# One short core instead of two, float32 products of u_b on it, and a longer ring of weight places on the long cores

## The chip, the cores and the metric

The kernel runs on the 8 NeuronCores of one Trainium2 chip at once. No core talks to another; the time is that of the slowest core, in microseconds. The number that counts is the median over runs.

## What is computed

The reference is one layer of a hybrid decoder for 512 prompt rows and 8 sample sequences of 8 new rows, each row 2048 wide. Cut to what matters:

```
proj = x @ w_in                    # u_a, gate_a, u_b, gate_b, m_a, m_b
# branch A: causal means over 2, 4, 8, 16 rows of u_a, a product with pool_w, times silu(gate_a)
# branch B: xc = conv over 4 rows of u_b (needs the 3 rows before)
r, i = sigmoid(xc @ lru_wa + ..), sigmoid(xc @ lru_wx + ..)      # 16 diagonal blocks of 128
h[t] = a[t] * h[t-1] + sqrt(1 - a[t]**2) * i * xc                # a[t] from r; needs all rows before
y_b  = h * silu(gate_b)
merged = sigmoid(m_a) * (y_a @ w_proj_a) + sigmoid(m_b) * (y_b @ w_proj_b)
y = layernorm(ALPHA * x + merged @ w_out)
```

Only the recurrence in `h` reaches back over all rows. The last rows of u_a and u_b and the last `h` are outputs too. All data is float32.

## The kernel before

**Who does what.** Each core owns 64 prompt rows. The recurrence needs every row before them, and rather than pass `h` between cores each core computes u_b again for a whole stream of rows. There are two roles. Six long cores (`LONG`) stream 512 rows (448 of history, padded with zeros for the early ones, and 64 of their own). Two short cores (`SHORT`) stream 160: 64 of history, 64 of their own, and 4 sample sequences of 8. Everything but u_b, the convolution and the recurrence is done for a core's own rows alone (64 on a long core, 96 on a short one), but with all the weights, so every core reads all weight blocks from HBM.

**Blocks.** A weight block is 128 x 1024 float32, 512 KB (0.524 MB). There are 32 u_b blocks, two for each of 16 tiles of 128 channels, and 208 row blocks for the other products. `Plan` writes one order of steps for TensorE: for every u_b tile 8 ticks, and behind ticks 3 and 7 (`ROW_BATCH` = 4) a burst of about 5 row blocks.

**Places.** The blocks go through a ring of places in SBUF: `UB_RAW` = 2 for u_b, `ROW_RAW` = 12 for row blocks and for the eight pieces of history of x (`x_hist`). SP issues every transfer in the order of `Plan.blocks` (L461 x_hist, L463 u_b, L465 rows), and before each it waits until TensorE has used the block that lay in the place. So a u_b block whose place isn't free holds back all row blocks behind it. When the first half of the last u_b tile is done, part of the split x is dead, and 12 further places (`tail_raw`) lie over it; the row blocks from there on, 47 of them, go there, next into the u_b places, then into the ring again. The last 32 of the 47 are `w_out`'s.

**Two ways to multiply.** Float32 products straight from the raw block (L556 for u_a, L561 for the rest on a long core). Or split ones: ScalarE copies the block rounded to `hi` (L639), VectorE writes `lo = raw - hi` (L784, in the place of the raw block), and TensorE makes three products in the rounded type, hi x hi, hi x lo, lo x hi (L496 to L498 for u_b, with the block as the stationary operand and the rows of x moving; L548, L549, L552 for rows, with 512 columns of the block moving). Both roles split u_b and x; the short role also splits the row blocks that multiply x. The gates of the recurrence are L508 to L510, the turns between layouts L592, L594 and L608, the pooling product L573. L561 on a long core puts the two halves of a block side by side into the array, as its own rows fill only 64 columns.

**Start and end.** Before the role is known, TensorE makes `WARM_UP` = 3 products of zeros (L1152). ScalarE and VectorE begin the layer's small parameters (L732, L799) before their first split. At the end the layer norm of the last rows (L909, L967 to L1027) and the stores stand behind the last block of `w_out`.

Of the kernel before, what the change touches and what calls it, by code (L numbers as in the profile page):

```python
# [23 lines left out]
P = 128  # L24
# [4 lines left out]
CORES = 8  # L29
# [8 lines left out]
LOOK = HIST + 1  # L38
# [11 lines left out]
WARM_UP = 3  # L50


UB_RAW, ROW_RAW, UB_HI, AHEAD = 2, 12, 2, 6
ROW_BATCH = 4
# [42 lines left out]
class Plan:  # L97
# [3 lines left out]
    def __init__(self, r):  # L101
        self.r = r
        self.steps, self.blocks, self.units, self.turns = [], [], [], []
        self.mixing, self.mix_in = None, {}
        self.at, self.due, self.todo, self.tick_end = {}, [], [], []
        for unit in FIRST + BETWEEN:
            self.unit(unit)
        done = 0
        ticks, blocks = DT * UB_TICKS - ROWS_FROM, sum(s[0] == "row" for s in self.todo) - LEFT
        for n in range(DT):  # L110
            for t in range(UB_TICKS):
                if t % (UB_TICKS // UB_PARTS) == 0:
                    self.block(("u_b", n, t * UB_PARTS // UB_TICKS))
                if n == 0:
# [24 lines left out]
        self.ranks()  # L139
        self.follow()  # L140
# [50 lines left out]
    def ranks(self):  # L191
# [11 lines left out]
        self.is_split = [b[0] in ("u_b", "x_hist") or b[0] == "row" and b[1] in self.r.split_kinds for b in self.blocks]  # L203
        split_rows = [j for j, b in enumerate(self.blocks) if b[0] == "row" and self.is_split[j]]
        self.hi, self.hi_before = self.places(("u_b",), {"u_b": range(UB_HI)})
        for k, j in enumerate(split_rows):
            self.hi[j] = UB_HI + k % self.r.row_hi
            self.hi_before[j] = split_rows[k - self.r.row_hi] if k >= self.r.row_hi else None
        ub, rows = list(range(UB_RAW)), list(range(UB_RAW, UB_RAW + ROW_RAW))
# [4 lines left out]
        places = list(range(UB_RAW + ROW_RAW, UB_RAW + ROW_RAW + self.r.tail_raw))  # L214
# [14 lines left out]
        made = {j: begins[ub_blocks[k - 1]] if k else 0 for k, j in enumerate(ub_blocks)}  # L229
# [54 lines left out]
class Role:  # L284


    def __init__(self, name, hist, samples, halves, split_kinds, row_hi, tail_raw):
        self.name, self.hist, self.samples, self.halves = name, hist, samples, halves
        self.split_kinds, self.row_hi, self.tail_raw = split_kinds, row_hi, tail_raw
# [5 lines left out]
        self.tail_early = DT // 2 * 2 * self.u // HALF  # L295
# [13 lines left out]
def inputs_of(r):  # L309

    s = {"x_own": (P, DT, r.xo), "x_hist": (HIST_PARTS, P, DT // HIST_PARTS * r.older), "x_rows": (r.tok, D),
         "keep": (P, r.starts), "mean": (r.xo, GROUPS, r.tok), "pick": (8, 8, r.tok)}
    if r.samples:
# [18 lines left out]
def allocate(nc, ctx, r, shared):  # L332

    b = dict(shared)
    b["hi"] = put(nc, ctx, r.name, "hi", [P, UB_HI + r.row_hi, HALF], F32R)
# [16 lines left out]
    for name, shape, dt in (  # L352
            ("small_raw", [P, 2 * P], F32), ("small_hi", [P, 2 * P], F32R), ("small_lo", [P, 2 * P], F32R),
            ("ya_s", [P, PT, r.tok], F32), ("yb_s", [P, DT, r.tok], F32), ("x_own", [P, DT, r.xo], F32),
            ("silu_a", [r.tok, PW], F32), ("val", [r.tok, 2, PANEL], F32), ("low", [r.tok, PANEL], F32), ("gate_tok", [r.tok, PANEL], F32),
            ("silu_bt", [P, 8, r.tok], F32), ("l_work", [P, DT], F32),
            ("params", [P, PARAMS], F32), ("bias_ri", [P, 2 * DT], F32), ("neg_c2", [P, DT], F32), ("pos_c4", [P, DT], F32),
            ("pool_half", [P, PT], F32), ("ident", [r.tok, r.tok], F32), ("keep", [P, r.starts], F32),
            ("pick", [8, 8, r.tok], F32), ("bias", [8, PANEL], F32),
            ("conv_rows", [P, DT, r.conv_rows], F32), ("h_rows", [P, DT, r.h_rows], F32),  # L360
            ("conv_ext", [P, r.cext], F32), ("conv_x", [P, r.xe], F32), ("decay", [P, r.xe], F32), ("half", [P, r.xe], F32), ("root", [P, r.xe], F32),
            ("gx", [P, r.xe], F32)):
        b[name] = put(nc, ctx, r.name, name, shape, dt)
# [6 lines left out]
    if r.samples:  # L370
# [3 lines left out]
           [("x_s", [P, DT, 2 * r.u], F32R)],  # L374
# [29 lines left out]
def place(plan, j, first, tail):  # L404

    k = plan.raw[j] - UB_RAW - ROW_RAW
    return first[:, plan.raw[j], :] if k < 0 else tail[:, k, :]
# [28 lines left out]
WARM_SLOT = UB_RAW + ROW_RAW - 1  # L436


def sync_program(sp, nc, r, b, plan, s, io, landed):
# [5 lines left out]
    for j, block in enumerate(plan.blocks):  # L445
# [3 lines left out]
        if own_piece(block) is not None:  # L449
            x_own(own_piece(block))  # L450
        if plan.raw[j] == WARM_SLOT and plan.raw_count[j] == 1:
            sp.wait_ge(s.warm, 1)
            sp.wait_ge(s.table_loaded, 1)
# [26 lines left out]
def tensor_program(pe, nc, r, b, plan, s, ps, landed):  # L480
# [37 lines left out]
    def row(u, kind, p, h):  # L518
# [20 lines left out]
        for a in range(2):  # L539
# [3 lines left out]
            if plan.is_split[j]:  # L543
                rows = slice(r.older if kind == "u_a" else r.hist, r.u)
                x_hi, x_lo = b.x_s[:, k, rows], b.x_s[:, k, r.u:][:, rows]
# [12 lines left out]
            x = b.x_own[:, k, LOOK:] if kind in TANH else {"proj_a": b.ya_s, "proj_b": b.yb_s, "out": b.m_s}[kind][:, k, :]  # L558
# [59 lines left out]
def scalar_program(act, nc, r, b, plan, s, ps, io, landed):  # L618
# [22 lines left out]
    def x_own(part):  # L641
        k = own_tiles(part)
        act.wait_ge(x_own_landed(s)[part], 16)
        act.activation(b.x_s[:, k, r.older:r.u], b.x_own[:, k, :], ACT.Copy).then_inc(s.x_hi, 1)
# [86 lines left out]
    act.wait_ge(s.param_step, 1)  # L731
    act.activation(b.softplus[1], b.softplus[0], ACT.Exp, scale=-1.0).then_inc(s.param_exp, 1)  # L732
    do = {"small_load": small_load, "small_hi": small_hi, "copy_ub": copy_ub, "conv_split": conv_split, "gate_tanh": gate_tanh, "decay_parts": decay_parts,
          "sum": sum_, "use": use, "take": take}
    for i in range(len(plan.behind)):
# [3 lines left out]
        if i == plan.at["u_b", 0, UB_TICKS - 1]:  # L739
# [18 lines left out]
def vector_program(dve, nc, r, b, plan, s, ps):  # L758
# [27 lines left out]
    def x_own(part):  # L786
        k = own_tiles(part)
        dve.wait_ge(s.x_hi, part + 1)
        dve.tensor_tensor(b.x_s[:, k, r.u + r.older:], b.x_own[:, k, :], f32(b.x_s[:, k, r.older:r.u]), ALU.subtract).then_inc(s.x_lo, 1)
# [209 lines left out]
    params_exp()  # L999
    do = {"conv": conv, "conv_split": conv_split, "gated": gated, "less": less, "root": root, "decay": decay, "drive": drive, "scan": scan,  # L1000
          "y_b": y_b, "sum": sum_, "use": use, "mix_use": mix_use, "take": take}
    for i in range(len(plan.behind)):
# [3 lines left out]
        if i == plan.at["u_b", 1, 2]:  # L1006
# [23 lines left out]
def pool_program(pool, nc, r, b, plan, s, io):  # L1030
# [33 lines left out]
    def take(t):  # L1064
# [5 lines left out]
        pool.dma_start(state[0:HIST, :], b.ua_tok[LOOK + OWN - HIST:LOOK + OWN, :]).then_inc(s.pool_stored, 16)  # L1070
        for a in range(r.samples):
            first, new = HIST * (1 + a), LOOK + OWN + a * NEW
# [38 lines left out]
def build(nc, io):  # L1111
    plans = [Plan(r) for r in ROLES]
    with ExitStack() as ctx:
        role_sb = ctx.enter_context(nc.sbuf_tensor("role_sb", [1, 1], I32))

        with ExitStack() as one:
            raw = put(nc, one, "all", "raw", [P, UB_RAW + ROW_RAW, HALF])
        shared = {"raw": raw, "lo": put(nc, ctx, "all", "lo", [P, UB_RAW + ROW_RAW, HALF], F32R),
                  "hi": None}
        buffers = []  # L1120
        for r in ROLES:
            with ExitStack() as one:
                buffers.append(allocate(nc, one, r, shared))
        ps = ctx.enter_context(nc.psum_tensor("ps", [P, 8, 512], F32))
        s = namedtuple("Semaphores", SEMAPHORES)(*(ctx.enter_context(nc.semaphore(n)) for n in SEMAPHORES))
        landed = [ctx.enter_context(nc.semaphore(f"landed{i}")) for i in range(UB_RAW + ROW_RAW + max(r.tail_raw for r in ROLES))]
# [144 lines left out]
```

## Time and profile before

| | us |
|---|---|
| median of 3 runs (lowest to highest) | 498.25 (497.83 to 498.62) |
| the profiled execution, its own time | 497.53 |
| its slowest core, core 1, from first to last instruction | 495.7 |
| core 1: TensorE, VectorE, ScalarE busy | 448.5, 234.2, 188.2 |
| the other long cores (0, 2, 3, 4, 5) | 492.6, 491.7, 494.8, 494.7, 495.3 |
| the short cores (6, 7) | 493.4, 487.7 |

Cores 0 to 5 are long, 6 and 7 short. Core 1 moves 135.99 MB at a mean of 274 GB/s; the highest that a slice of a fortieth of its span shows is 343 GB/s. Busy shares are means over a span whose stages have different limits, so each stage must be read by itself: a start in which TensorE waits for weights, a long middle, and a tail after the last u_b tile. A busy TensorE in the profile is one that has work in it; how fast it is going is the distance from one start to the next. A float32 product leaves two records, a rounded one leaves one.

### The profile page before, as it was taken

How to read it: one execution, taken by the hardware profiler on the slowest of the kernel's cores; microseconds unless marked ns; L12 is line 12 of the kernel's file. 1: busy time of each engine (PE TensorE's matmuls, PEld its weight loads, DVE VectorE, ACT ScalarE, POOL GpSimd, SP SyncE). 2: the span in 40 equal slices, each digit the busy share in tenths (PEclk: the TensorE clock that was granted, in tenths of full speed). 3: DMA queues.
4: the chain of work that ended last, by engine and by line, in shares of the span. 5: the costliest groups of instructions: out<-in, count | busy, mean ns of one | idle time of the engine just before them, and what ended most of it. 6: DMA issues, size and time to landing. Idle time of an engine off the chain costs nothing.

```text
span 495.7 us, 5107 instructions; the slowest of 8 cores (487.7 to 495.7 us)
## 1 busy us (share of the span) xinstructions
PE 448.5 (90%) x1790; PEld 236.1 (48%) x1790; DVE 234.2 (47%) x365; ACT 188.2 (38%) x256; POOL 24.9 (5%) x60
## 2 busy tenths in 40 slices
PE   4797899999999999999999999999999998695750
PEld 1563555565655545656565545555545552131110
DVE  2622544262756352545464654446253638731225
ACT  3621340615363533454535263536163538210000
POOL 0010100100000000000000000000000000010002
PEclk8799999999999999999999999999999998897995
DMA  6999967968797976697989888879769999999952
GB/s 183 322 343 323 331 243 254 294 189 294 261 313 224 297 238 209 231 328 253 338 258 291 276 303 260 272 257 336 263 214 298 295 342 341 316 323 300 324 190 48
DMA packets 39923, 135.99 MB, mean 274 GB/s; under 512 B 4739, under 2 KB 7539, under 8 KB 39570
## 3 DMA queue, kind: packets, MB, share of 16 engines
q1 hardware_dynamic: 36610, 130.56, 80.0%
q10 hardware_dynamic: 2944, 3.35, 2.2%
q0 software_dynamic: 336, 1.67, 1.4%
q8 instruction: 17, 0.28, 0.2%
q14 instruction: 16, 0.13, 0.1%
HBM read 134.95 MB, written 0.62 MB: 273 GB/s over the span
## 4 chain that ended last, share of the span: by engine, by line
PE 74%; DMA 15%; DVE 5%; ACT 2%; issue 1%; SPq 1%; POOL 0%; ACTq 0%; DVEq 0%
PE ps L561 28%; PE ps L496 12%; PE ps L497 11%; PE ps L498 11%; DMA sb_all_raw<-ub_w 6%; PE ps L556 5%; DMA sb_long_tail_raw<-row_w 5%; DMA sb_all_raw<-row_w 4%; PE ps L516 2%; PE ps L508 1%; PE ps L509 1%; PE ps L510 1%; DVE sb_long_z L1027 1%; DVE sb_long_z L1026 1%; PE ps L573 1%
## 5 line engine op out<-in xcount | busy, mean ns | idle before, releaser
L496 PE MATMUL ps<-sb_long_x_s,sb_long_hi 128*128 128x512 f32 x256 | 106.5, 416 | 11.2 <-DVE sb_long_x_s L784 8.4
L561 PE MATMUL ps<-sb_all_raw,sb_long_x_own 128*64 128x512 f32 x448 | 111.5, 600 | 0.0
L497 PE MATMUL ps<-sb_long_x_s,sb_long_hi 128*128 128x512 f32 x256 | 102.4, 400 | 0.0
L498 PE MATMUL ps<-sb_long_x_s,sb_all_lo 128*128 128x512 f32 x256 | 102.2, 399 | 0.0
L784 DVE TENSOR_TENSOR sb_all_lo<-sb_all_raw,sb_long_hi 128x1024 fp32r<-128x1024 f32 x32 | 39.1, 1223 | 70.9 <-ACT sb_long_hi L639 70.9
L496 PEld LDWEIGHTS ps<-sb_long_x_s,sb_long_hi 128*128 128x128 f32 x256 | 48.8, 191 | 45.2 <-issue 20.0
L561 PEld LDWEIGHTS ps<-sb_all_raw,sb_long_x_own 128*64 128x64 f32 x448 | 31.8, 136 | 63.5 <-issue 63.1
L701 ACT ACTIVATE sb_long_low<-ps 64x512 f32<-64x512 f32 x30 | 17.8, 594 | 105.2 <-PE ps L561 105.2
L639 ACT ACTIVATE sb_long_hi<-sb_all_raw 128x1024 fp32r<-128x1024 f32 x32 | 33.8, 1057 | 55.3 <-DMA sb_all_raw<-ub_w 55.3
L498 PEld LDWEIGHTS ps<-sb_long_x_s,sb_all_lo 128*128 128x128 f32 x256 | 48.9, 191 | 11.9
L497 PEld LDWEIGHTS ps<-sb_long_x_s,sb_long_hi 128*128 128x128 f32 x256 | 48.9, 191 | 10.8 <-issue 0.5
L936 DVE TENSOR_TENSOR sb_long_val<-ps,sb_long_low 64x512 f32<-64x512 f32 x26 | 17.7, 682 | 70.9 <-ACT sb_long_low L701 70.9
L655 ACT ACTIVATE sb_long_small_hi<-sb_long_small_raw 128x256 fp32r<-128x256 f32 x16 | 6.6, 415 | 92.9 <-PE ps L510 92.9
L833 DVE SCALAR_TENSOR_TENSOR sb_long_conv_x<-sb_long_conv_ext,sb_long_params,sb_long_conv_x 128x512 f32<-128x512 f32 x48 | 36.1, 752 | 1.7
L1034 POOL TENSOR_TENSOR sb_long_small_lo<-sb_long_small_raw,sb_long_small_hi 128x256 fp32r<-128x256 f32 x16 | 12.9, 807 | 342.5 <-ACT sb_long_small_hi L655 342.5
L556 PE MATMUL ps<-sb_all_raw,sb_long_x_own 128*80 128x512 f32 x64 | 28.3, 593 | 0.8 <-DMA sb_all_raw<-row_w 0.8
L561 PE MATMUL ps<-sb_all_raw,sb_long_m_s 128*64 128x512 f32 x80 | 19.8, 604 | 3.4 <-DMA sb_all_raw<-row_w 3.2
L693 ACT ACT_TABLE_LOAD x16 | 20.5, 1283 | 0.3
L561 PE MATMUL ps<-sb_long_tail_raw,sb_long_m_s 128*64 128x512 f32 x48 | 14.2, 726 | 7.1 <-DMA sb_long_tail_raw<-row_w 7.1
L889 DVE TENSOR_TENSOR_SCAN sb_long_root<-sb_long_decay,sb_long_gx 128x512 f32<-128x512 f32 x16 | 19.6, 1225 | 0.5
L909 DVE SCALAR_TENSOR_TENSOR sb_long_val<-sb_long_z,ps 64x512 f32<-64x512 f32 x4 | 2.7, 680 | 35.8 <-PE ps L561 35.8
L561 PE MATMUL ps<-sb_all_raw,sb_long_yb_s 128*64 128x512 f32 x80 | 18.2, 597 | 0.0
(107 smaller groups left out, 412.1 us busy)
## 6 DMA issues: line engine op xcount, KB each, us to landing
sb_all_raw<-row_w SPq DMA_DIRECT2D x184, 512.0 KB, 8.5
sb_all_raw<-ub_w SPq DMA_DIRECT2D x32, 512.0 KB, 5.0
sb_long_tail_raw<-row_w SPq DMA_DIRECT2D x24, 512.0 KB, 18.1
sb_all_raw<-long_x_hist SPq DMA_DIRECT2D x8, 432.0 KB, 11.4
sb_long_small_raw<-lru_w ACTq DMA_DIRECT2D x16, 128.0 KB, 5.1
sb_long_pool_w<-pool_w ACTq DMA_DIRECT2D x1, 1024.0 KB, 11.4
sb_long_x_own<-long_x_own SPq DMA_DIRECT2D x4, 160.0 KB, 10.1
sb_long_z<-long_x_rows POOLq DMA_DIRECT2D x1, 512.0 KB, 9.7
```

The costliest lines, as they stand in the source:

```text
L496: pe.matmul(out, hi, b.x_s[:, k, 0:r.u], start=k == 0, stop=False)
L497: pe.matmul(out, hi, b.x_s[:, k, r.u:], start=False, stop=False)
L498: ins = pe.matmul(out, lo, b.x_s[:, k, 0:r.u], start=False, stop=k == DT - 1)
L556: ins = pe.matmul(bank[0:r.xo], b.x_own[:, k, :], w, start=first and a == 0, stop=last and a == 1)
L561: ins = pe.matmul(out, x, w, start=begin, stop=end)
L639: act.activation(dst, src, ACT.Copy).then_inc(s.hi_ready, 1)
L693: act.activation(b.root[:, :], b.half[:, :], ACT.Sqrt, scale=0.25).then_inc(s.root_ready, 1)
L701: act.activation(b.low[:, :], ps[OWN:P, BANK_ROW[u % 2], :], ACT.Copy).then_inc(s.row_low, 1)
L784: dve.tensor_tensor(dst, src, f32(hi), ALU.subtract).then_inc(s.dve_lo, 1)
L833: ins = dve.scalar_tensor_tensor(out=b.conv_x[:, :], in0=b.conv_ext[:, k:k + X], scalar=col(CONV_W + k * DT), in1=b.conv_x[:, :], op0=ALU. ...
L889: dve.tensor_tensor_scan(b.root[:, :], b.decay[:, :], b.gx[:, :], 0.0, ALU.mult, ALU.add).then_inc(s.h_ready, 1)
L936: dve.tensor_tensor(b.val[:, u % 2, :], src, b.low[:, :], ALU.add).then_inc(s.row_val, 1)
```

## The change

The roles are cut anew. One core is short; it takes prompt rows 0 to 63, with nothing before them, and all 8 sample sequences: 128 rows, all of them its own. Seven cores are long. The short role no longer splits u_b: it multiplies raw blocks with raw x in float32. It has no history and so no `x_hist`. Its splits of x cover all 128 rows, and its row blocks are split as before. The long role gets 3 u_b places instead of 2 and 14 row places instead of 12, with the same 12 tail places; its order of steps is the same, `batch` = 4. The short role gets 3 and 12, and 3 tail places instead of 5. `WARM_UP` is 6. The work on the small parameters moves from ahead of the first split to behind ticks 3 (VectorE) and 4 (ScalarE) of the first u_b tile. The rest of the diff carries the sizes through and gives the cores their rows.

```diff
-WARM_UP = 3
-UB_RAW, ROW_RAW, UB_HI, AHEAD = 2, 12, 2, 6
-ROW_BATCH = 4
+WARM_UP = 6
+UB_RAW, UB_HI, AHEAD = 3, 2, 6
...
-                if tick >= 0 and t % ROW_BATCH == ROW_BATCH - 1:
+                if tick >= 0 and t % every == every - 1:
...
-        ub, rows = list(range(UB_RAW)), list(range(UB_RAW, UB_RAW + ROW_RAW))
+        ub, rows = list(range(UB_RAW)), list(range(UB_RAW, self.r.ring))
...
+        self.ring = UB_RAW + row_raw
         self.main = hist + OWN
         self.tok = OWN + samples * NEW
         self.u = hist + self.tok
-        self.xo = LOOK + self.tok
+        self.xo = look + self.tok
...
-LONG = Role("long", SEQ - OWN, 0, True, (), 0, 12)
-SHORT = Role("short", OWN, 4, False, ON_X, 7, 5)
+LONG = Role("long", SEQ - OWN, HIST + 1, 0, True, False, (), 0, 14, 12, UB_TICKS // 2)
+SHORT = Role("short", 0, 0, 8, False, True, ON_X, 7, 12, 3, UB_TICKS // 2)
...
     def u_b(n, t):
         j = plan.at["block", "u_b", n, t * UB_PARTS // UB_TICKS]
+        if r.raw_ub:
+            pe.wait_ge(landed[plan.raw[j]], 16 * plan.raw_count[j])
+            if n == 0:
+                pe.wait_ge(x_own_landed(s)[t * OWN_PARTS // UB_TICKS], 16)
+            if n >= 2 and t == 0:
+                pe.wait_ge(s.ub_copied, n - 1)
+            for k in range(t * UB_K, (t + 1) * UB_K):
+                c = k % (DT // UB_PARTS)
+                ins = pe.matmul(ps[:, BANK_UB[n % 2], 0:r.u], raw_block(b, plan, j)[:, c * P:(c + 1) * P], b.x_own[:, k, :], start=k == 0, stop=k == DT - 1)
+            return ins
...
     small_load(0)
-    act.wait_ge(s.param_step, 1)
-    act.activation(b.softplus[1], b.softplus[0], ACT.Exp, scale=-1.0).then_inc(s.param_exp, 1)
...
+        if i == plan.at["u_b", 0, 4]:
+            act.wait_ge(s.param_step, 1)
+            act.activation(b.softplus[1], b.softplus[0], ACT.Exp, scale=-1.0).then_inc(s.param_exp, 1)
...
     dve.memset(b.conv_ext[:, 0:CH], 0.0).then_inc(s.pads_zero, 1)
-    params_exp()
...
+        if i == plan.at["u_b", 0, 3]:
+            params_exp()
...
-    shorts = SEQ // OWN - (CORES - 2)
+    shorts = 8 // SHORT.samples
     longs = CORES - shorts
```

## Rows read from the trace of the kernel before

**Rows 1.** span and granted clock of every core, of eight

```profile
core 1: 495.7 us, clock 0.964
...
core 6: 493.4 us, clock 0.953
core 7: 487.7 us, clock 0.953
```

**Rows 2.** core 1 by stretches; last columns PEclk, DMA share, GB/s

```profile
12.50:62.50 50.00, 42.52 (x151) 25.65 (x152) 21.23 (x38) 16.42 (x23) 3.04 (x4) 0.93 0.99 330
62.50:368.00 305.50, 305.50 (x1244) 169.66 (x1243) 150.03 (x229) 133.53 (x177) 13.23 (x37) 1.00 0.82 271
368.00:372.00 4.00, 4.00 (x20) 2.17 (x20) 2.48 (x4) 0.63 (x1) 0.00 (x0) 1.00 0.00 1
372.00:392.00 20.00, 20.00 (x90) 11.97 (x86) 9.30 (x14) 9.97 (x14) 1.05 (x3) 1.00 0.99 299
392.00:478.00 86.00, 69.24 (x281) 24.36 (x280) 39.06 (x62) 21.89 (x33) 4.27 (x10) 0.92 0.99 323
```

**Rows 3.** chain of core 1, its start: start us, us, what

```profile
29.70 16.07 DMA sb_all_raw<-ub_w
...
45.79 1.06 ACT sb_long_hi L639
...
55.46 0.50 PE ps L508
```

**Rows 4.** order of time, core 1, SP queue: start us, us

```profile
370.20 0.33 SPq L463 DMA_DIRECT2D sb_all_raw<-ub_w  x1
370.58 3.57 SPq L465 DMA_DIRECT2D sb_all_raw<-row_w  x5
380.43 0.33 SPq L463 DMA_DIRECT2D sb_all_raw<-ub_w  x1
380.81 5.80 SPq L465 DMA_DIRECT2D sb_all_raw<-row_w  x7
392.06 12.68 SPq L465 DMA_DIRECT2D sb_long_tail_raw<-row_w  x12
...
448.04 14.42 SPq L465 DMA_DIRECT2D sb_all_raw<-row_w  x9
```

**Rows 5.** end of the chain of core 1

```profile
461.06 18.10 DMA sb_all_raw<-row_w
479.30 1.09 PE ps L561 x4
```

**Rows 6.** order of time, core 1, TensorE

```profile
381.73 4.51 PE L561 MATMUL ps<-sb_all_raw,sb_long_yb_s 128*64 128x512 f32 x20
...
435.43 1.94 PE L561 MATMUL ps<-sb_all_raw,sb_long_m_s 128*64 128x512 f32 x8
```

**Rows 7.** groups of TensorE on core 7, a short core

```profile
L496 PE MATMUL ps<-sb_short_x_s,sb_short_hi 128*128 128x160 f32 x256 | 73.9, 289 | 11.7 <-DVE sb_short_x_s L784 11.7
```

**Rows 8.** order of time, core 7, TensorE

```profile
87.27 0.46 PE L592 MATMUL ps<-sb_short_mean,sb_short_ua_tok 112*128 112x96 f32 x2
87.66 0.46 PE L594 MATMUL ps<-sb_short_mean_hist,sb_short_pool_hist 60*128 60x96 f32 x2
...
379.85 0.28 PE L498 MATMUL ps<-sb_short_x_s,sb_all_lo 128*128 128x160 f32 x1
379.96 0.28 PE L508 MATMUL ps<-sb_short_conv_x_hi,sb_short_small_hi 128*128 128x172 f32 x1
```

**Rows 9.** chain of core 6: four float32 products of 256 moving columns

```profile
138.32 1.73 PE ps L573 x8
```

**Rows 10.** chain of core 1: four float32 products of 64 moving columns

```profile
108.55 0.84 PE ps L592 x8
```

**Rows 11.** order of time, core 7, its start

```profile
7.64 0.36 SPq L443 DMA_DIRECT2D sb_short_x_own<-short_x_own  x1
...
17.53 0.47 PE L496 MATMUL ps<-sb_short_x_s,sb_short_hi 128*128 128x160 f32 x1 [11.65 <-DVE sb_short_x_s L784]
```

More of the change, by code:

```diff
@@ L113, in __init__ @@
                     self.block(("u_b", n, t * UB_PARTS // UB_TICKS))
-                if n == 0:
+                if n == 0 and r.older:
                     self.block(("x_hist", t))
@@ L202, in ranks @@
         self.done = {j: k + 1 for k, j in enumerate(order)}
-        self.is_split = [b[0] in ("u_b", "x_hist") or b[0] == "row" and b[1] in self.r.split_kinds for b in self.blocks]
+        self.is_split = [b[0] == "u_b" and not self.r.raw_ub or b[0] == "x_hist" or b[0] == "row" and b[1] in self.r.split_kinds for b in self.blocks]
         split_rows = [j for j, b in enumerate(self.blocks) if b[0] == "row" and self.is_split[j]]
-        self.hi, self.hi_before = self.places(("u_b",), {"u_b": range(UB_HI)})
+        ub_hi = 0 if self.r.raw_ub else UB_HI
+        self.hi, self.hi_before = ({}, {}) if self.r.raw_ub else self.places(("u_b",), {"u_b": range(UB_HI)})
         for k, j in enumerate(split_rows):
-            self.hi[j] = UB_HI + k % self.r.row_hi
+            self.hi[j] = ub_hi + k % self.r.row_hi
             self.hi_before[j] = split_rows[k - self.r.row_hi] if k >= self.r.row_hi else None
-        ub, rows = list(range(UB_RAW)), list(range(UB_RAW, UB_RAW + ROW_RAW))
+        ub, rows = list(range(UB_RAW)), list(range(UB_RAW, self.r.ring))
         raw, before = self.places(("u_b", "row", "x_hist"), {"u_b": ub, "row": rows, "x_hist": rows})
@@ L213, in ranks @@
         k = rows.index(raw[tail])
-        places = list(range(UB_RAW + ROW_RAW, UB_RAW + ROW_RAW + self.r.tail_raw))
+        places = list(range(self.r.ring, self.r.ring + self.r.tail_raw))
+        if split_rows:
+            last_ub = max(last_ub, split_rows[-1], key=lambda j: last[j])
         every, latest = places + ub + rows[k:] + rows[:k], {}
@@ L329, in put, with allocate @@
     return stack.enter_context(nc.sbuf_tensor(f"sb_{prefix}_{name}", shape, dt))
-def allocate(nc, ctx, r, shared):
-    b = dict(shared)
-    b["hi"] = put(nc, ctx, r.name, "hi", [P, UB_HI + r.row_hi, HALF], F32R)
+def allocate(nc, ctx, r, raw):
+    b = {"raw": raw}
+    b["lo"] = put(nc, ctx, r.name, "lo", [P, r.ring, HALF], F32R)
+    b["hi"] = put(nc, ctx, r.name, "hi", [P, (0 if r.raw_ub else UB_HI) + r.row_hi, HALF], F32R)
     def region(name, *groups):
@@ L404, in place @@
 def place(plan, j, first, tail):
-    k = plan.raw[j] - UB_RAW - ROW_RAW
+    k = plan.raw[j] - plan.r.ring
     return first[:, plan.raw[j], :] if k < 0 else tail[:, k, :]
@@ L435 @@
 FIRST_STREAMED = 1
-WARM_SLOT = UB_RAW + ROW_RAW - 1
+WARM_SLOT = UB_RAW + 11
 def sync_program(sp, nc, r, b, plan, s, io, landed):
@@ L450, in sync_program @@
             x_own(own_piece(block))
+        if not r.older and block == ("u_b", 0, 1):
+            for part in range(OWN_PARTS):
+                x_own(part)
         if plan.raw[j] == WARM_SLOT and plan.raw_count[j] == 1:
@@ L730, in scalar_program @@
     small_load(0)
-    act.wait_ge(s.param_step, 1)
-    act.activation(b.softplus[1], b.softplus[0], ACT.Exp, scale=-1.0).then_inc(s.param_exp, 1)
+    own_steps = [plan.at["u_b", 0, part] for part in range(OWN_PARTS)]
     do = {"small_load": small_load, "small_hi": small_hi, "copy_ub": copy_ub, "conv_split": conv_split, "gate_tanh": gate_tanh, "decay_parts": decay_parts,
@@ L738, in scalar_program @@
                 split(j)
-        if i == plan.at["u_b", 0, UB_TICKS - 1]:
+        if not r.older and i in own_steps:
+            x_own(own_steps.index(i))
+        if i == plan.at["u_b", 0, 4]:
+            act.wait_ge(s.param_step, 1)
+            act.activation(b.softplus[1], b.softplus[0], ACT.Exp, scale=-1.0).then_inc(s.param_exp, 1)
+        elif i == plan.at["u_b", 0, UB_TICKS - 1]:
             act.dma_start(b.mean[:, :, :], io[r.name + "_mean"]).then_inc(s.pool_landed, 16)
@@ L998, in vector_program @@
     dve.memset(b.conv_ext[:, 0:CH], 0.0).then_inc(s.pads_zero, 1)
-    params_exp()
+    own_steps = [plan.at["u_b", 0, part] for part in range(OWN_PARTS)]
     do = {"conv": conv, "conv_split": conv_split, "gated": gated, "less": less, "root": root, "decay": decay, "drive": drive, "scan": scan,
@@ L1005, in vector_program @@
                 split(j)
-        if i == plan.at["u_b", 1, 2]:
+        if not r.older and i in own_steps:
+            x_own(own_steps.index(i))
+        if i == plan.at["u_b", 0, 3]:
+            params_exp()
+        elif i == plan.at["u_b", 1, 2]:
             params_rest()
@@ L1116, in build @@
         with ExitStack() as one:
-            raw = put(nc, one, "all", "raw", [P, UB_RAW + ROW_RAW, HALF])
-        shared = {"raw": raw, "lo": put(nc, ctx, "all", "lo", [P, UB_RAW + ROW_RAW, HALF], F32R),
-                  "hi": None}
+            raw = put(nc, one, "all", "raw", [P, max(r.ring for r in ROLES), HALF])
         buffers = []
@@ L1122, in build @@
             with ExitStack() as one:
-                buffers.append(allocate(nc, one, r, shared))
+                buffers.append(allocate(nc, one, r, raw))
         ps = ctx.enter_context(nc.psum_tensor("ps", [P, 8, 512], F32))
         s = namedtuple("Semaphores", SEMAPHORES)(*(ctx.enter_context(nc.semaphore(n)) for n in SEMAPHORES))
-        landed = [ctx.enter_context(nc.semaphore(f"landed{i}")) for i in range(UB_RAW + ROW_RAW + max(r.tail_raw for r in ROLES))]
+        landed = [ctx.enter_context(nc.semaphore(f"landed{i}")) for i in range(max(r.ring + r.tail_raw for r in ROLES))]
         block = ctx.enter_context(nc.Block())
@@ L1231 @@
             for t in range(OWN):
-                mean[LOOK + t + 1 - w:LOOK + t + 1, g, t] = f(1) / f(min(first + t + 1, w))
+                mean[max(r.look + t + 1 - w, 0):r.look + t + 1, g, t] = f(1) / f(min(first + t + 1, w))
             for n in range(r.samples):
@@ L1235 @@
                     at = OWN + n * NEW
[L1236 removed]
+                    mean[r.look + at + max(t + 1 - w, 0):r.look + at + t + 1, g, at + t] = f(1) / f(w)
                     mean_hist[HIST * n + min(HIST + t + 1 - w, HIST):HIST * (n + 1), g, at + t] = f(1) / f(w)
[L1238 to L1240 removed]
+            mean[r.look + np.arange(r.tok), g, np.arange(r.tok)] -= 1
+        mine = {"x_own": x[:, :, r.older:], "x_rows": stream[r.hist:], "pick": pick, "mean": mean, "keep": np.broadcast_to(keep, (P, r.starts))}
+        if r.older:
+            mine |= {"x_hist": x[:, :, :r.older].reshape(P, HIST_PARTS, -1).transpose(1, 0, 2)}
         if r.samples:
```

37 lines of the change are left out of this document (17 added, 20 removed).

## The prediction

> **What bounds it now.** I read the view of all cores first: the long core 1 is the slowest with 495.7 us, and the two short cores, 493.4 and 487.7, lie close behind [rows 1]. The change touches both roles, so each needs its own sum, and the slower one counts. Next I cut core 1 into stretches. The reader is to see three regimes [rows 2]. From 12.5 to 62.5 us the DMA engines are busy 0.99 of the time at 330 GB/s and TensorE isn't full: transfers bound it. From 62.5 to 392 us TensorE is busy without a gap and the DMA share is 0.82 up to 368; from 368 to 372 us nothing moves at all (1 GB/s), the ring is full and waits for TensorE. From 392 to 478 us the DMA is full again, 0.99 at 323 GB/s, and TensorE is busy only 69.2 of 86 us.
>
> The chain of waits says what ends the start: a u_b block issued at 29.70 lands 16 us later, its splits and the convolution behind it lead to the gates at 55.46 [rows 3], and from there TensorE never stops until the tail. The order of SP's issues shows the stretch before the tail [rows 4]: a u_b block at 370.20 with 5 row blocks, one at 380.43 with 7, then from 392.06 four groups of 12, 14, 12 and 9 blocks, 47 in all (the first and the last of the four stand there). At the end, the last block waits 18.10 us for its transfer and only one group of products and the layer norm follow [rows 5]. So 478 us is when the last byte lands, and the core ends 18 us after it.
>
> **Long cores, the middle.** Their steps on TensorE are unchanged, and they fill 62.5 to 392 us. Nothing there gets shorter. What changes is how far SP may run ahead. One block is 0.524 MB, 1.62 us at the tail's 323 GB/s.
>
> What is left to move at 392.06 now: the 14 transfers issued from 370.20 on are 7.34 MB [rows 4], the engines moved 20 x 0.299 = 5.98 MB from 372 to 392 us [rows 2], so 1.36 MB, 2.6 blocks, are still in the queue. Then 47 row blocks, and 3 blocks' worth of x, gamma and beta, which GpSimd's queue brings in the tail (512 KB each). Together 52.6 blocks, 27.6 MB; 86 us at 323 GB/s are 27.8 MB, so the sum closes.
>
> What will be left: two more row places mean that 2 of the 47 are issued ahead, 45 stay. And the order changes. The u_b block that SP issued at 380.43 had to wait for the second half of the tile before; with three places its place came free a half tile earlier, so it and the rows behind it aren't held back. Row places come free as TensorE uses rows, 5 in the burst before 370 to 375 us and 5 in the burst from 381.73 to 386.24 [rows 6]. That makes 10 row blocks and one u_b block from 370 to 392 us, 5.77 MB, less than the 5.98 MB that were moved in that time. I take it that the queue is empty at 392. The price of that is a fresh start: between the issue at 370.20 and the first bytes lie about 2 us [rows 2, 4]. So 48 blocks, 25.2 MB, at 323 GB/s are 77.9 us, and 392.06 + 2 + 77.9 = 472.0 us, where it was 478: 6.0 us less.
>
> Bounds: if the queue drains less than I think (2.6 blocks left as before) only the two places count, 3.2 us; without the fresh start and with nothing left it is 4.6 blocks, 7.5 us. Does another thing then end last? The products of `w_out` begin at 435.43 (8 records are two blocks), and a burst of 20 records, five blocks, runs 4.51 us [rows 6], 0.90 a block. 32 blocks are 28.8 us, so TensorE could be done at 464, 8 us before the new landing. The DMA stays the bound, and the gain passes whole to the end.
>
> **Long cores, the start.** The transfers stand in one queue in the same order as before, with the same bytes ahead of the u_b block that lands at 45.76 [rows 3], and the queue was never empty after 12.5 us. A third u_b place lets SP issue it earlier, into a queue that has the same work ahead of it: 0, and I take bounds of 1 us either way. The parameters on VectorE and ScalarE move behind ticks 3 and 4: under 1 us of work, which falls where both wait for x. If that cover were gone it would cost that 1 us. Three more warm products end before x is there; the half speed at which the first products run now (PEclk 0.93 over the stretch) may go, but the half tile after them waits for a block anyway: 0.
>
> **The short core.** It loses 32 splits of u_b on each of ScalarE and VectorE. On TensorE it swaps 768 rounded products, 3 groups of 256 [rows 7], for 256 float32 ones. The old ones start 0.11 us apart [rows 8], 85 us. The new one has two records. A record with 256 moving columns takes 1.73 / 8 = 0.216 us [rows 9], so 128 columns stream in 0.108; a rounded record with the same 128-wide stationary takes 0.11. I take 0.111, 0.222 for a product, 57 us in all, 28 less. Bounds: 0.21 from the long core's 64 columns (0.84 us for four) [rows 10], and 0.39 from the short core's 96 columns, where products of 112 and 60 rows alternate [rows 8], 100 us in all. I go by the former since all the new products have one shape. The start also shortens: its first product ran at 17.53, though the first x was issued at 7.64 [rows 11], and now it needs only raw x and the raw block; I take 5 us. 487.7 - 28 - 5 = 455, well under the long cores, and core 6, now long, takes a long core's time.
>
> **Sum.** 495.7 - 6.0 = 489.7 for the slowest core. The profiled execution's own time was 1.8 us over its span (497.53), and the median lies 0.7 above that: 492.2 us. That is 6.0 off the median of 498.25.
>
> **Rivals.**
> Small gain: the third u_b place frees nothing, the 2.6 blocks stay in the queue and yet the fresh start is paid; 3.2 - 2 = 1.2 us, 497.0. For it speaks that TensorE paces SP through the row places too; against it the idle stretch just before 370 and the u_b block at 380.43 that stands ahead of seven rows [rows 4].
>
> Short core last (slower): a float32 product costs 0.39 us, as in [rows 8]. TensorE then has 100 us where it had 85, and 487.7 + 15 - 5 = 497.7 by core 7, 503.4 by core 6, which was 5.7 longer; with 2.5 on top 500 to 506, say 502. It decides from 0.36 us a product, where core 7's sum reaches 489.7. Against it: 96 columns should not cost nearly what 256 cost, and the alternating shapes are a reason of their own. The Trainium skill (TensorE: Matmul & The Clock Gate, The mechanism) says that a weight load overlaps a running product only if it goes to other rows of the array, and (LDWEIGHTS) that loading P columns takes P / 1.2 ns; by an estimate from that page load and stream would come one after the other, 0.43 us for such a product, and the short core would be last. The trace doesn't bear it out for the rounded products of [rows 8], which start 0.11 us apart, about the time of the load alone by that page.
>
> Late start (slower): SP runs further ahead, and blocks behind it in the queue take part of the rate from the u_b block that ends the start. Five blocks stand behind it; if all went first it would be 8 us later, 500. It decides from 3.7 blocks, which eat the 6.0 us. One queue with one order speaks against it.
>
> **Chances.** Forecast, 490.2 to 495.1 with bounds and start: 0.60. Small gain, up to 498.3: 0.22, of which 0.08 is within 0.2%. Short core last 0.08, late start 0.06. More than 7.5 us gained 0.04. A measurement of this kernel can tell about 0.2% from no change. So faster 0.78, same 0.08, slower 0.14. The likeliest case's own range is 490.2 to 495.1; the one below takes in most of the small gain.
>
> **What would show it.** In the changed kernel's long cores: TensorE full from about 62 to 392 us as before; a u_b issue that no longer splits the rows before the tail; 45 issues after that point; DMA quiet just before it; the last landing near 472. The gates of the first tile at 55.5. On the short core: starts of the new records 0.11 us apart and a span near 455. It is wrong if the tail's rate isn't 323 GB/s, if the start slips, or if the last core is the short one.

## The result, and the profile after

The median of 5 runs went from 498.25 to 494.29 us (493.19 to 494.93). Against runs of the kernel before on the same chip the ratio is 0.9915, 95% interval 0.9892 to 0.9937: faster, by about 4.2 us where 6.0 were forecast. Whatever the kernel, some executions take several per cent longer with one die at a lower granted clock, and all ratios here are of the others alone. The profiled execution took 494.29 us by its own time.

All cores of the changed kernel. Core 2 is the slowest; 1 and 2 are long, 6 was short and is now long, 7 is the short one:

```profile
core 1: 491.4 us, clock 0.967
core 2: 492.4 us, clock 0.962
...
core 6: 484.3 us, clock 0.970
core 7: 473.8 us, clock 0.953
```

The long cores scatter by some us from run to run, so I compare core 1 with itself: 491.4 where it was 495.7 [rows 1]. Core 1 of the changed kernel in the stretches of [rows 2], with the same columns:

```profile
12.50:62.50 50.00, 42.58 (x152) 25.19 (x153) 21.92 (x41) 16.59 (x24) 2.69 (x4) 0.94 0.99 331
62.50:368.00 305.50, 305.50 (x1245) 169.66 (x1244) 149.82 (x229) 132.39 (x177) 13.23 (x37) 1.00 0.84 275
368.00:372.00 4.00, 4.00 (x19) 2.09 (x19) 2.33 (x4) 0.63 (x1) 0.00 (x0) 1.00 0.78 277
372.00:392.00 20.00, 20.00 (x88) 12.10 (x86) 9.45 (x14) 10.12 (x14) 1.05 (x3) 1.00 0.89 274
392.00:478.00 86.00, 70.23 (x288) 24.82 (x286) 40.76 (x65) 22.35 (x34) 4.27 (x10) 0.92 0.92 300
```

Start and middle are as they were. The stretch in which nothing moved (368 to 372) now moves at 277 GB/s, and after 392 us the core has 86 x 300 = 25.8 MB left, where it had 27.8 (86 x 323). The same stretch cut finer shows where the bytes end:

```profile
390.00:392.00 2.00, 2.00 (x11) 1.36 (x11) 1.93 (x4) 0.41 (x2) 0.00 (x0) 1.00 0.96 366
392.00:394.00 2.00, 2.00 (x10) 0.58 (x10) 1.40 (x3) 1.00 (x2) 0.00 (x0) 1.00 0.62 244
394.00:396.00 2.00, 2.00 (x12) 0.57 (x8) 1.85 (x4) 0.00 (x0) 0.00 (x0) 1.00 0.82 248
...
392.00:472.00 80.00, 66.87 (x276) 24.14 (x274) 38.90 (x62) 21.75 (x33) 4.27 (x10) 0.91 0.99 320
472.00:474.00 2.00, 1.64 (x8) 0.45 (x8) 0.00 (x0) 0.00 (x0) 0.00 (x0) 1.00 0.24 96
```

The queue isn't idle just before 392 (0.96). It only thins out for the 4 us after it, and the last bytes move at about 472.6. The order of SP's issues on core 1 of the changed kernel answers to [rows 4]:

```profile
371.45 0.42 SPq L472 DMA_DIRECT2D sb_all_raw<-ub_w  x1
371.93 14.53 SPq L474 DMA_DIRECT2D sb_all_raw<-row_w  x9
391.92 12.36 SPq L474 DMA_DIRECT2D sb_long_tail_raw<-row_w  x12
404.32 21.27 SPq L474 DMA_DIRECT2D sb_all_raw<-row_w  x17
425.63 24.78 SPq L474 DMA_DIRECT2D sb_long_tail_raw<-row_w  x12
450.45 8.28 SPq L474 DMA_DIRECT2D sb_all_raw<-row_w  x4
```

One u_b block no longer stands between the rows, and 12 + 17 + 12 + 4 = 45 blocks are left where 47 were. The chain of core 1 answers to [rows 3, 5]: the u_b block that ends the start, the gates, and the last weight block.

```profile
23.99 21.62 DMA sb_all_raw<-ub_w
...
55.32 0.50 PE ps L527
...
457.65 17.03 DMA sb_all_raw<-row_w
```

The u_b block is issued 5.7 us earlier and lands at the same time (45.61 where it was 45.76). The last block lands at 474.68 where it was 479.16: 4.5 us earlier, and the core ends 4.3 earlier.

The short core 7: the group of TensorE with the 512 records of u_b, then a piece of its chain.

```profile
L503 PE MATMUL ps<-sb_short_x_own,sb_all_raw 128*128 128x128 f32 x512 | 66.2, 284 | 10.1 <-DMA sb_short_x_own<-short_x_own 8.1 <-DMA sb_all_raw<-ub_w 2.0
```

```profile
353.26 1.78 PE ps L503 x16
```

Sixteen records in 1.78 us are 0.111 us each, 0.222 for a float32 product. (The mean of 284 ns in the group is the time that one is under way, and the records overlap.) Its start, in order of time, answers to [rows 11]:

```profile
14.21 2.05 PE L503 MATMUL ps<-sb_short_x_own,sb_all_raw 128*128 128x128 f32 x8 [5.16 <-DMA sb_short_x_own<-short_x_own]
...
38.08 0.80 PE L566 MATMUL ps<-sb_short_hi,sb_short_x_s 128*128 128x512 f32 x1 [11.34 <-DVE sb_short_x_s L811]
```

u_b starts 3.3 us earlier than before, and then TensorE stands for 11.34 us until the splits of x are made.

### The profile page after: what moved, and what is told of

It is laid out like the page before. It is cut to its first block, busy times and chain, and to the rows that moved or that the text cites. A ratio compares the mean times of both kernels' runs of the same rounds, so it can differ in the third digit from the quotient of the medians.

```text
span 492.4 us, 5119 instructions; the slowest of 8 cores (473.8 to 492.4 us)
## 1 busy us (share of the span) xinstructions
PE 451.3 (92%) x1796; PEld 238.3 (48%) x1796; DVE 234.6 (48%) x365; ACT 187.0 (38%) x256; POOL 24.6 (5%) x60
## 4 chain that ended last, share of the span: by engine, by line
PE 73%; DMA 17%; DVE 4%; ACT 2%; issue 1%; SPq 1%; POOL 0%; ACTq 0%; DVEq 0%
PE ps L579 27%; PE ps L515 12%; PE ps L517 11%; PE ps L516 11%; DMA sb_long_tail_raw<-row_w 6%; PE ps L574 5%; DMA sb_all_raw<-ub_w 5%; DMA sb_all_raw<-row_w 4%; DMA sb_all_raw<-long_x_hist 3%; PE ps L535 2%; PE ps L527 1%; PE ps L528 1%; PE ps L529 1%; DVE sb_long_z L1053 1%; DVE sb_long_z L1052 1%
## 5 line engine op out<-in xcount | busy, mean ns | idle before, releaser
L517 PE MATMUL ps<-sb_long_x_s,sb_long_lo 128*128 128x512 f32 x256 | 102.7, 401 | 0.0
L806 DVE TENSOR_TENSOR sb_long_lo<-sb_all_raw,sb_long_hi 128x1024 fp32r<-128x1024 f32 x32 | 39.1, 1221 | 54.0 <-ACT sb_long_hi L657 54.0
L517 PEld LDWEIGHTS ps<-sb_long_x_s,sb_long_lo 128*128 128x128 f32 x256 | 49.2, 192 | 11.9
L579 PE MATMUL ps<-sb_all_raw,sb_long_m_s 128*64 128x512 f32 x80 | 18.7, 600 | 0.7 <-DMA sb_all_raw<-row_w 0.7
## 6 DMA issues: line engine op xcount, KB each, us to landing
sb_long_tail_raw<-row_w SPq DMA_DIRECT2D x24, 512.0 KB, 16.8
```

The source lines that it names most:

```text
L517: ins = pe.matmul(out, lo, b.x_s[:, k, 0:r.u], start=False, stop=k == DT - 1)
L579: ins = pe.matmul(out, x, w, start=begin, stop=end)
L806: dve.tensor_tensor(dst, src, f32(hi), ALU.subtract).then_inc(s.dve_lo, 1)
```

## The experiments

Kernels of one session ran on the same chip and share its runs of the kernel before. Every ratio is to that kernel. Beside the time I use the landing of the last weight block (start and length of the last such transfer in the chain), as a mean over the long cores named, since single cores scatter by 2 or 3 us. Two such means of six cores can differ by about 1 us by that scatter alone (an estimate from it).

### Which part of the change brings the gain

The changed kernel again, as the measure:

> The changed kernel once more, beside the next three on one chip. Both theories: ratio to the kernel before 0.992 (0.989 to 0.994), about 494.3 us. On long cores SP's last 47 row blocks are 45 after the point where the tail places come free, last landing near 474.5.

Measured: 494.29 us, ratio 0.9916 (0.9896 to 0.9936).

The ring of the kernel before, with everything else changed:

```diff
-UB_RAW, UB_HI, AHEAD = 3, 2, 6
+UB_RAW, UB_HI, AHEAD = 2, 2, 6
-LONG = Role("long", SEQ - OWN, HIST + 1, 0, True, False, (), 0, 14, 12, UB_TICKS // 2)
+LONG = Role("long", SEQ - OWN, HIST + 1, 0, True, False, (), 0, 12, 12, UB_TICKS // 2)
```

> New roles (one short, seven long cores), raw u_b products, 6 warm products, moved parameters, but the old ring of 2 u_b and 12 row places on the long cores. Theory A (the gain is what the longer ring brings ahead of the tail): the gain is gone, ratio 1.000 (0.997 to 1.003), about 498.3 us, 47 blocks issued in the tail, last landing near 479. Theory B (the new roles, or the earlier start of the layer, bring it): ratio 0.992, 494.3 us.

Measured: 0.9999 (0.9986 to 1.0011). The new roles, the float32 products, the warm-up and the moved parameters bring nothing together; the whole gain is the ring. (`UB_RAW` holds for both roles, but the short core isn't last in either kernel.)

Only the third u_b place taken back (14 row places stay):

```diff
-UB_RAW, UB_HI, AHEAD = 3, 2, 6
+UB_RAW, UB_HI, AHEAD = 2, 2, 6
```

> The changed kernel with 2 u_b places and 14 row places. Theory A: two blocks fewer in the tail, but the last u_b block again holds back the rows behind it and the queue still has about 2.6 blocks at the start of the tail: gain 3.2 us, ratio 0.9935, about 495.1 us. If the third u_b place is what matters: ratio 1.000.

Measured: 0.9992 (0.9977 to 1.0006). That is a miss: two row places alone bring nothing. SP's issues on its core 1, and the stretches before the tail and the tail:

```profile
370.68 0.33 SPq L472 DMA_DIRECT2D sb_all_raw<-ub_w  x1
371.05 3.83 SPq L474 DMA_DIRECT2D sb_all_raw<-row_w  x5
380.91 0.33 SPq L472 DMA_DIRECT2D sb_all_raw<-ub_w  x1
381.29 5.80 SPq L474 DMA_DIRECT2D sb_all_raw<-row_w  x9
392.54 12.29 SPq L474 DMA_DIRECT2D sb_long_tail_raw<-row_w  x12
```

```profile
368.00:372.00 4.00, 4.00 (x20) 2.37 (x20) 2.91 (x5) 0.63 (x1) 0.00 (x0) 1.00 0.11 40
372.00:392.00 20.00, 20.00 (x89) 12.05 (x86) 8.71 (x13) 10.13 (x13) 1.05 (x3) 1.00 0.95 293
392.00:478.00 86.00, 69.73 (x277) 24.94 (x277) 39.74 (x63) 21.85 (x33) 4.26 (x10) 0.88 1.00 322
```

The two places do their work: 9 rows are issued behind the u_b block where it was 7, and 45 stay. But the queue stands still at 368 to 372 us here too (40 GB/s) and is busy from there to the end. From that still moment on 16 + 45 = 61 transfers are left. Before it was 14 + 47 = 61 as well [rows 4]. Two blocks were only issued earlier within a stretch in which the queue is full anyway, and 27.7 MB stay after 392 where 27.8 did. The other long cores show the same still moment, each just ahead of its own u_b issue (core 0 of this kernel: 4 GB/s from 366 to 368 us, issue at 368.45). On some of them the queue thins out once more ahead of the next u_b block (core 0: 131 GB/s from 378 to 380, issue at 378.68). The count doesn't depend on which moment is taken: from that block on it is 1 + 9 + 45 = 55 here, and 1 + 7 + 47 = 55 in [rows 4].

Only the two row places taken back (three u_b places stay):

```diff
-LONG = Role("long", SEQ - OWN, HIST + 1, 0, True, False, (), 0, 14, 12, UB_TICKS // 2)
+LONG = Role("long", SEQ - OWN, HIST + 1, 0, True, False, (), 0, 12, 12, UB_TICKS // 2)
```

> The changed kernel with 3 u_b places and the old 12 row places. Theory A: 47 blocks in the tail as before, the queue is empty at its start: 2.6 blocks (4.2 us) less in it, 2 us paid for the fresh start, gain 2 us, ratio 0.996, about 496.2 us. If only the row places matter: ratio 1.000.

Measured: 0.9958 (0.9943 to 0.9972). The same stretches of its core 1:

```profile
368.00:372.00 4.00, 4.00 (x20) 2.12 (x20) 2.40 (x4) 0.63 (x1) 0.00 (x0) 1.00 0.90 298
372.00:392.00 20.00, 20.00 (x88) 12.02 (x86) 9.37 (x14) 10.04 (x14) 1.05 (x3) 1.00 0.90 268
392.00:478.00 86.00, 70.11 (x284) 24.34 (x284) 39.00 (x62) 21.82 (x33) 4.26 (x10) 0.92 0.97 313
394.00:396.00 2.00, 2.00 (x12) 0.57 (x8) 1.85 (x4) 0.00 (x0) 0.00 (x0) 1.00 0.62 154
```

The third u_b place ends the standstill (298 GB/s where it was 1), and 26.9 MB stay. Now the queue thins out just after the first issue of the tail (0.62 from 394 to 396, where the kernel with two u_b places has 1.04). On all six long cores together, the share from 2 to 4 us after that issue is 0.77 in the mean, and 1.0 with two u_b places. So little is left in the queue at that point, a row block issued earlier has also been moved earlier, and a row place counts: two of them take it to 25.8 MB. The means over cores 0 to 5 follow:

| | u_b, row places | MB after 392 us, core 1 | mean last landing | ratio |
|---|---|---|---|---|
| before | 2, 12 | 27.8 | 477.4 | 1 |
| old ring | 2, 12 | see below | 478.7 | 0.9999 |
| third u_b place taken out | 2, 14 | 27.7 | 477.8 | 0.9992 |
| two row places taken out | 3, 12 | 26.9 | 477.1 | 0.9958 |
| the change | 3, 14 | 25.8 | 473.1 | 0.9915 |

The first and the last row are from the session of the result, the three between from the first session of experiments; the changed kernel run again there has 473.3. Core 1 of the old ring begins its tail 1.2 us earlier than the others, so its bytes after 392 us can't be set beside theirs. The mean landing of the fourth row fell by less than its time did (1.6 us under the old ring of the same session, where 0.41% are 2.0), which is within the scatter of the cores.

A place in between, in the third session, whose own measure was

> The changed kernel again, in one session with the next three, as their measure. Ratio to the kernel before 0.9915, as in the first session; core 1's last weight block lands near 474.5, the short core ends near 474.

Measured: 0.9891 (0.9853 to 0.9930).

```diff
-LONG = Role("long", SEQ - OWN, HIST + 1, 0, True, False, (), 0, 14, 12, UB_TICKS // 2)
+LONG = Role("long", SEQ - OWN, HIST + 1, 0, True, False, (), 0, 13, 12, UB_TICKS // 2)
```

> The changed kernel with 13 row places on the long cores instead of 14 (three u_b places stay). With 12 the ratio was 0.9958, with 14 it is 0.9915. Revised theory (the queue is as good as empty ahead of the tail once the third u_b place is there, so each row place is one block, 1.6 us, of the tail): 0.9937, core 1's last landing halfway, near 476.2. Rival (a threshold: only with 14 places does the queue run empty): 0.9955 to 0.996 as with 12. Other rival (the gain saturates at 13): 0.9915.

Measured: 0.9929 (0.9899 to 0.9959), and a last landing of 473.7 as mean over cores 1 to 5, where the changed kernel beside it has 472.2. One place less is 1.5 us later, about a block (1.6). That speaks for one block per place, but it is hardly more than the scatter of such means, and the interval of the ratio shuts out neither the threshold (0.9955) nor a gain that is complete at 13.

A fourth u_b place, paid for with one row place, in the second session:

```diff
-UB_RAW, UB_HI, AHEAD = 3, 2, 6
+UB_RAW, UB_HI, AHEAD = 4, 2, 6
-LONG = Role("long", SEQ - OWN, HIST + 1, 0, True, False, (), 0, 14, 12, UB_TICKS // 2)
+LONG = Role("long", SEQ - OWN, HIST + 1, 0, True, False, (), 0, 13, 12, UB_TICKS // 2)
```

> The changed kernel with 4 u_b and 13 row places, the same 17 in all. Theory A': a third u_b place lets the queue run empty before the tail, a fourth adds nothing, and one row place fewer leaves 46 blocks instead of 45: 1.6 us slower than the changed kernel, ratio 0.995. Theory E (what counts is the sum of places): ratio 0.992.

Measured: 0.9945 (0.9919 to 0.9970). On core 1, 8 rows are issued behind the last u_b block and 46 stay, the same as with 13 row places and three u_b places. So the fourth u_b place moves no further row block ahead of the tail, and the row place that it costs is missed. The mean last landing over cores 0 to 5 is 477.2. The kernel of the next section, with 14 row places and in the same session, has 473.7. That is more than the 1.6 us of one block, and what the rest is was not looked for.

In the second session the changed kernel was not run as it is. All times there are some 6 us longer (505.25 for the kernel before), and core 6 is the slowest in most runs: as a long core it had a granted clock of 0.94 or 0.95 from 62 to 400 us, where the same core had 1.00 in the first session. So a part of what the tail gains may be hidden there.

### The start

The warm-up and the parameters put back as they were:

```diff
-WARM_UP = 6
+WARM_UP = 3
...
+    act.wait_ge(s.param_step, 1)
+    act.activation(b.softplus[1], b.softplus[0], ACT.Exp, scale=-1.0).then_inc(s.param_exp, 1)
...
+    params_exp()
```

> The changed kernel with 3 warm products and the layer's small parameters again ahead of the first split. Theory A: the start is bound by the bytes ahead of the second u_b block of tile 1, so nothing changes, ratio 0.992 (0.990 to 0.994), gates of tile 0 at about 55. Theory D (the warmer clock and the earlier first split carry part of the gain): 1 to 3 us slower, ratio 0.994 to 0.998.

Measured: 0.9924 (0.9897 to 0.9951). The interval alone doesn't shut out a loss of 1 us, as it reaches into the range of theory D. The traces do: the first gates of cores 0 to 5 begin at 53.1 to 55.7 us, 54.1 in the mean, and in the kernel with the norm's loads last, which has the new start and ran in the same session, at 54.0 in the mean. The start is bounded by transfers, as in [rows 2].

### Bytes in the tail that aren't weights

gamma and beta, which GpSimd's queue brings in the middle of the tail (512 KB each), issued by SP behind the last weight block instead:

```diff
+    sp.wait_ge(s.part_ready, plan.parts[-1])
+    sp.wait_ge(s.turn_done, len(plan.turns))
+    sp.dma_start(b.gamma[:, :], io["ln_g"].partition_broadcast(r.tok)).then_inc(s.norm_landed, 16)
+    sp.dma_start(b.beta[:, :], io["ln_b"].partition_broadcast(r.tok)).then_inc(s.norm_landed, 16)
```

> The changed kernel, with the loads of gamma and beta (512 KB each on a long core) issued by SP behind its last weight block instead of by GpSimd in the middle of the tail. Theory A (the end is when the last weight byte lands, and every byte ahead of it counts): 1.05 MB less ahead of it, 3.2 us at the tail's rate, and the norm finds gamma and beta landed: about 491.1 us, ratio 0.985. Rival C (TensorE or the chain through the last products ends the tail anyway, or the norm now waits for gamma and beta): 494.3 us, ratio 0.992.

Measured in the second session: 0.9888 (0.9854 to 0.9922). And in the third:

> The changed kernel with the broadcast loads of gamma and beta issued behind the last weight block instead of in the middle of the tail. Theory A (the tail is bounded by the bytes ahead of the last weight block): three blocks' worth of transfer time move behind it, but the two loads themselves then stand ahead of the layer norm's last part. Last weight block of core 1 near 472 instead of 474.5, the end 1 to 3 us earlier, ratio 0.986 to 0.990. Rival G (the loads are slow by themselves, about 200 GB/s in the tail, and the core's end waits for them): no better than the changed kernel or worse, 0.991 to 0.995, with the layer norm waiting for the loads.

Measured: 0.9908 (0.9876 to 0.9939), beside 0.9891 for the changed kernel. The last block of core 1 lands at 473.7, where 472 was expected; the mean over cores 1 to 5 is 472.8, no earlier than the changed kernel's 472.2. In the second session the nearest measure, the changed kernel with its roles on other cores (below), has the same 0.9888. No gain is shown, and theory A's 0.985 lies outside both intervals. The layer norm doesn't wait for the loads either: the chain of core 1 goes from the last block straight through the last products and the norm. The end of core 1 in the third session says why it isn't 3 us:

```profile
466.00:470.00 4.00, 1.17 (x6) 0.23 (x5) 0.00 (x0) 0.00 (x0) 0.00 (x0) 1.00 0.96 236
470.00:472.00 2.00, 1.97 (x4) 0.32 (x4) 0.00 (x0) 0.00 (x0) 0.00 (x0) 0.50 1.11 160
```

The loads are issued at 452.63 and 453.75 us, about 20 us ahead of the last landing. They share the engines with the last weights, and where they run the engines are busy (0.96 and 1.11) but move only 236 and 160 GB/s. The changed kernel in the same session moves 338 GB/s from 466 to 470. It pays earlier, in the middle of its tail: from 444 to 452 us, with the same two loads under way, its engines are 1.02 busy at 235 GB/s.

### The short core

Its place on the chip: the short role on core 0, the seven long ones on cores 1 to 7.

```diff
+    on = [CORES - 1, *range(CORES - 1)]
+    in_maps = [in_maps[c] for c in on]
...
+    res = [res[on.index(c)] for c in range(CORES)]
```

> The changed kernel with the short role on core 0 and the long roles on cores 1 to 7. Theory F (two neighbouring cores share a memory's rate, and the long core beside the short one gets more in its start and its tail): core 1 is the fastest long core, about 484.5 us, and core 6 lies with the others at 487 to 493. If core 6's 484.3 us have another cause, it keeps them. The time itself stays, 494.3 us.

Measured: 0.9888 (0.9847 to 0.9928) in the second session. In the profiled run the short core took 479.7 us, its neighbour core 1 490.3, and core 7, long now, 497.5. Core 6 took 493.7, where as the short core's neighbour it had 485.6 in the first session and 499.0 in this one. The spans show no clear pattern: theory F's 484.5 for core 1 didn't come. The rates in the tail do. The short core's last weight blocks have landed by 456 us. Here is core 6, its neighbour, from 456 to 464 in the third session's changed kernel (the other long cores move 320 to 354), then cores 1, 3 and 6 of this run, where core 1 is the neighbour:

```profile
456.00:464.00 8.00, 6.79 (x28) 1.36 (x24) 2.05 (x3) 0.59 (x1) 0.00 (x0) 1.00 1.03 410
```

```profile
460.00:472.00 12.00, 10.75 (x40) 2.14 (x38) 2.05 (x3) 0.59 (x1) 0.00 (x0) 0.95 1.02 406
460.00:472.00 12.00, 8.36 (x32) 1.59 (x28) 2.05 (x3) 0.59 (x1) 0.00 (x0) 0.99 0.98 325
460.00:472.00 12.00, 9.02 (x34) 2.04 (x36) 2.05 (x3) 0.59 (x1) 0.00 (x0) 1.00 1.02 366
```

The last block of the neighbour also takes less time from issue to landing: 15.1 us on core 1 here, 17.0 on core 6; with the short role on core 7 it is 15.3 on core 6 and 16.8 to 18.1 on the others (result). So a core whose neighbour has finished its transfers moves about 410 GB/s, and this went with the short role from core 6 to core 1. It shortens the tail of one long core by some 2 us (an estimate from the time of its last block). It doesn't shorten the time, which is set by the six other long cores, and in the second session a lower clock in the middle hides it on core 6.

All its splits of x ahead of those of its row blocks:

```diff
+        if not r.older and i == 0:
+            for part in range(OWN_PARTS):
+                x_own(part)
...
-        if not r.older and i in own_steps:
-            x_own(own_steps.index(i))
```

> The changed kernel with all splits of x on the short core ahead of its splits of row blocks. Theory S (the short core's missing 19 us are partly a start in which the x splits stand behind row splits that wait for a transfer): its first product with a row block, at 38.1 us now, moves to 33 to 35 us, and its span falls from 474 by 2 to 5 us. Rival T (the row block's transfer and the split engines bound it anyway): it starts earlier and the span stays within 1 us of 474. By both the slowest core and the time don't move, ratio 0.9915.

Measured: 0.9905 (0.9875 to 0.9935). Core 7 took 475.1 us, in other runs 469.6 to 472.0, where the changed kernel had 469.3 to 476.6. The first product with a row block moved by 12 us, from 38.12 in the same session's changed kernel to 26.11.

And yet nothing came of it. Here are 0 to 40 and 40 to 100 us of core 7, first of this kernel, then of the changed one in the same session:

```profile
0.00:40.00 40.00, 26.81 (x101) 19.13 (x102) 13.40 (x18) 13.96 (x19) 3.78 (x12) 0.83 0.84 253
40.00:100.00 60.00, 47.16 (x249) 40.27 (x248) 45.28 (x76) 36.34 (x49) 10.95 (x27) 0.86 0.96 318
```

```profile
0.00:40.00 40.00, 16.49 (x49) 11.30 (x50) 10.74 (x15) 10.74 (x15) 3.46 (x10) 0.68 0.82 250
40.00:100.00 60.00, 58.10 (x312) 49.52 (x311) 48.86 (x82) 39.49 (x54) 12.19 (x29) 0.96 0.99 328
```

TensorE does 10.3 us more up to 40 us and 10.9 less from there to 100; 74.0 and 74.6 us together. The chains of the two, in the same order, name the next wait, which ends in the first gates (L527):

```profile
30.92 24.50 DMA sb_all_raw<-row_w
...
58.04 0.50 PE ps L527
```

```profile
44.29 11.22 DMA sb_all_raw<-row_w
...
58.13 0.34 PE ps L527
```

The row block whose split stands ahead of the gates on VectorE is issued 13.4 us earlier and lands at the same time, 55.4 and 55.5. The start of the short core is bounded by its transfers too, and what is saved ahead of this wait is given back in it.

## Why the prediction was right, and where it missed

**Which core counts, and which resource.** Right. A long core is last, its middle is unchanged (TensorE full from 62.5 to 392), and the tail's transfers end the core. The old ring with all else changed (0.9999) shows that nothing else pays.

**The size of the tail term.** The step that missed is "I take it that the queue is empty at 392". The count began with an empty queue at 370, as [rows 2] show it for the kernel before. But the third u_b place had ended that still moment (277 GB/s from 368 to 372), and about 1.0 MB was still in the queue at 371.45: 5.2 MB were issued from there on, 5.6 were moved up to 392, and 0.6 were left. Forecast were 25.2 MB, a landing at 472.0 and 6.0 us; measured are 25.8 MB, last bytes at 472.6 and 4.5 us. The 0.6 MB more are 1.9 us at 320 GB/s. The 2 us for a fresh start were not paid as such, since the queue wasn't empty, it only thinned out: this and the rate together make a mean of 320 GB/s over the tail, at which the 25.2 MB would have taken 78.8 us and not 79.9. That gives 472.6. Another 0.8 us lie in the base: I took 478 as the end of the bytes before, and the stretch from 476 to 478 of that trace has a share of 0.54 only, which puts it at some 477.2. 6.0 - 0.6 - 0.8 = 4.6, and 4.5 were measured.

**The lower bound.** Wrong. "Only the two places count, 3.2 us" was meant as the case in which the third u_b place does nothing. The kernel with two more row places alone gained 0.08%, not 0.65. With the standstill before it, the queue is full from 372 us to the end, and what counts is how many transfers are left at its last idle moment, 61 with and without the places. For the same reason the rival of a small gain was priced wrongly: where the third u_b place frees nothing, nothing is gained. The runs show instead that the third u_b place gives 0.42% by itself, the two row places 0.08% by themselves, and both together 0.84%.

**The start.** Right: the block that ends it lands 0.15 us earlier and the gates stand at 55.32 (55.46 before), though it is issued 5.7 us earlier. The late start didn't come: in one queue, run-ahead only waits longer. The parameters and the warm products at 0 are borne out by the kernel with the old start.

**The short core.** The price of a float32 product was right, 0.222 us forecast and 0.222 in the chain. The Trainium skill (TensorE: Matmul & The Clock Gate, The mechanism) would have load and stream of the same rows one after the other, an estimate of 0.43 us; the trace, with 0.222, doesn't agree. The sum of 455 us was wrong by 19: measured are 473.8. TensorE's busy time fell by 21.8 us (447.3 to 425.5), not 28 (3.2 of the missing 6.2 are the warm products, 7.6 us where they took 4.4), and the start of u_b moved by 3.3 us and not 5, and that was given back at once (11.34 us idle at 38). The step that failed is counting TensorE's saved time as the core's: [rows 2] show for a long core that transfers bound the start, and I didn't read the short core by stretches. The miss stood off the path and cost the forecast nothing, as the core was still 18 us ahead of the slowest. That its start is bounded by transfers is shown by the kernel with early x splits, in which the gates stand at 58.04 as in the changed kernel (58.13); what sets its middle, where TensorE isn't quite full, was not tried.

## What to carry to other kernels

Find the last moment at which the transfer queue is idle and count what is left from there. In this kernel a buffer place paid only where it moved transfers across that moment, and a place for the block that holds the others up can be worth more than two for the others. When both are in short supply, the second kind may pay nothing until the first is there, so test them together and apart. A core's start that waits for transfers gives back what is saved on any engine within it.

## What was not expected of the hardware

Loads that spread one row of gamma or beta over 64 partitions kept the DMA engines 0.96 to 1.11 busy at 160 to 236 GB/s, where weight blocks move at 338; the busy share alone doesn't tell the rate. TensorE ran its last products at a granted clock of 0.50, the lower of its two levels (1.2 GHz), in the kernel with these loads last: four records took 1.99 us, where the changed kernel's last four take 1.09. It had been idle for most of the stretches before, waiting for transfers (1.17 of 4 us busy from 466 to 470). A long core beside the short one moved 406 to 410 GB/s once the short core's transfers were done, where the others moved 320 to 381 in the same 8 or 12 us as long as they had blocks left, and this went with the short role to another core. No run shows what the two cores share. And a core of the same number needn't be alike on two chips: core 6 as a long core was the fastest of the long ones in the first session (485.6 us) and the slowest in the second (499.0).
